# Sampled states moved within the second FFN, and two residuals ahead of their norms

### What does this kernel compute?

```python
def swiglu(x, w_up, w_down):
    gate, up = jnp.split(x @ w_up, 2, axis=-1)
    return (jax.nn.silu(gate) * up) @ w_down

# per layer
hp = layer_norm(ALPHA * hp + 0.5 * swiglu(hp, ffn1_w_up[l], ffn1_w_down[l]), ln1_g[l], ln1_b[l])
...
ms, kbs, vbs, ss = sample_mixers(hs, ...)          # one retention step per sampled token
hp = layer_norm(ALPHA * hp + mp, ln2_g[l], ln2_b[l])
hs = layer_norm(ALPHA * hs + ms, ln2_g[l], ln2_b[l])
hp = layer_norm(ALPHA * hp + 0.5 * swiglu(hp, ffn2_w_up[l], ffn2_w_down[l]), ln3_g[l], ln3_b[l])

# the sampled retention step, per head
#   S_new = gamma * S + k v^T ;  o = S_new^T q ;  then a norm per head, a gate and an output projection
```

### Which lines change?

The second FFN of block 0 now does 8 of the 16 sampled states in its up units, one every seven units from unit 13, and the other 8 one behind each of the eight down projections. The end of the sampled retention (transpose, group norm, gate, transpose back) moves from the last up units there to the up units 3 to 13 of block 1's first FFN. The residuals of tiles 6 and 7 are added right after tile 5's norm, and their norms come behind up units 1 and 4 instead of ahead of unit 0 and behind unit 2. The third token group's first unit is now unit 10 instead of unit 8, because five values of j instead of four run over the first two groups ahead of it; the transposes and casts of tiles 6 and 7 move with that. The change to the units holds for the second FFN of both blocks.

```diff
     else:
-        first = [(j, g) for g in range(2) for j in range(3)] + [(3, 0), (3, 1), (0, 2), (1, 2), (2, 2), (3, 2)]
+        first = [(j, g) for g in range(2) for j in range(3)] + [(3, 0), (3, 1), (4, 0), (4, 1)] + [(j, 2) for j in range(5)]
...
-SMP_AT = {9 + 3 * x: x for x in range(NS)}
-SMP_END = 60
+NSU = 8
+SMP_AT = {13 + 7 * x: x for x in range(NSU)}
+KV_AT = {(5 + 7 * x) // 3: x for x in range(NSU)}
+SMP_END = 3
...
 # TensorE, second FFN
-                    if u == 5:
+                    if u == 6:
                         tr_hT(l6)
-                    if u == 8:
+                    if u == 10:
                         tr_hT(l7)
...
                     up_unit(blk, 1, u)
+                    if blk == 0 and u - 1 in SMP_AT:
+                        smp_state(SMP_AT[u - 1])
+                e.wait_ge(*done("d_wdn", blk, 1, NP2 - 1))
+                for i, t in enumerate(tiles_of(blk, "f2")):
+                    down(blk, 1, t)
                     if blk == 0:
-                        smp_unit(u)
-                e.wait_ge(*done("d_wdn", blk, 1, NP2 - 1))
-                for t in tiles_of(blk, "f2"):
-                    down(blk, 1, t)
+                        smp_state(NSU + i)
...
 # VectorE, second FFN
-                layer_norm(LN_AT[(blk, "m", 6)])
+                add_residual(LN_AT[(blk, "m", 6)])
+                add_residual(LN_AT[(blk, "m", 7)])
                 for u in range(len(up_units(blk, 1))):
-                    if u == 0:
-                        add_residual(LN_AT[(blk, "m", 7)])
-                    if u == 3:
+                    if u == 2:
+                        normalize(LN_AT[(blk, "m", 6)])
+                    if u == 5:
                         normalize(LN_AT[(blk, "m", 7)])
                     gate_up(blk, 1, u)
+                    if blk == 0 and u in SMP_AT:
+                        smp_new(SMP_AT[u])
+                for i, t in enumerate(tiles_of(blk, "f2")):
                     if blk == 0:
-                        smp_unit(u)
-                for t in tiles_of(blk, "f2"):
+                        smp_new(NSU + i)
                     layer_norm(LN_AT[(blk, "f2", t)])
...
 # GpSimd, second FFN
-                    if blk == 0 and 1 <= j - NW <= NS:
-                        smp_kv(j - NW - 1)
+                    if blk == 0 and j - NW in KV_AT:
+                        smp_kv(KV_AT[j - NW])
...
-                for t in tiles_of(blk, "f2"):
+                for i, t in enumerate(tiles_of(blk, "f2")):
+                    if blk == 0:
+                        smp_kv(NSU + i)
                     inv_ln(LN_AT[(blk, "f2", t)])
...
 # sync queue, second FFN
-                    for x in range(NS):
+                    for x in range(NSU):
                         smp_store(x)
-                for t in tiles_of(blk, "f2"):
+                for i, t in enumerate(tiles_of(blk, "f2")):
+                    if blk == 0:
+                        smp_store(NSU + i)
                     put_h(LN_AT[(blk, "f2", t)])
```

More of the change, by code:

```diff
@@ L624, in smp_slot, with smp_state, smp_end @@
                     smp_pv()
[L627 to L634, removed]
+            def smp_state(x):
+                e.wait_ge(*done("s_Sn", x))
+                b = take(("s_so", x), ("s_oT", x))
+                for h in range(4):
+                    ins = e.matmul(ps[:, b, h:h + 1], lhsT=Sp[x % 6][:, h, :], rhs=qkT32[:, h, x:x + 1], start=True, stop=True)
+                ins.then_inc(*mark("s_so", x))
+            def smp_end(u):
                 if u == SMP_END:
@@ L640, in smp_unit @@
                     ins.then_inc(*mark("ri", 0, SMP))
-                if u == SMP_END + 4:
+                if u == SMP_END + 10:
                     e.wait_ge(*done("rg", 0, SMP))
@@ L716, in _ @@
                     up_unit(blk, 0, u)
+                    if blk == 1:
+                        smp_end(u)
                 if blk == 0:
@@ L937, in smp_slot, with ev_state @@
                     e.copy(out=orTs[:, 0:4, :], in_=ps[:, C.bank.get(("s_pv",), 0), 0:64].rearrange("p (b h) -> p h b", h=4)).then_inc(*mark("s_oaT"))
[L939 to L947, removed]
+            def ev_state(x):
+                e.wait_ge(*done("s_so", x))
+                e.copy(out=oTs[:, :, x], in_=ps[:, C.bank.get(("s_so", x), 0), 0:4]).then_inc(*mark("s_oT", x))
             def tail(f, blk):
@@ L982, in _ @@
                     silu(blk, 0, u)
+                    if blk == 1 and u == SMP_END + 3:
+                        group_out(0, SMP)
+                    if blk == 1 and u == SMP_END + 10:
+                        ev_orT(0, SMP)
                 if blk == 0:
@@ L1060, in _ @@
                 for u, (j, g) in enumerate(up_units(blk, 1)):
-                    if u == 2:
-                        cast_hb(l6)
                     if u == 3:
                         ev_hT(l5)
-                    if u == 5:
+                    if u == 4:
+                        cast_hb(l6)
+                    if u == 6:
                         ev_hT(l6)
+                    if u == 7:
                         cast_hb(l7)
-                    if u == 8:
+                    if u == 10:
                         ev_hT(l7)
                     silu(blk, 1, u)
-                    if blk == 0:
-                        smp_unit(u)
+                    if blk == 0 and u - 1 in SMP_AT:
+                        ev_state(SMP_AT[u - 1])
+                if blk == 0:
+                    for x in range(NSU, NS):
+                        ev_state(x)
         @block.vector
@@ L1248, in smp_slot, with smp_new @@
                     e.tensor_scalar(out=p_s[:], in0=p_s[:], scalar1=smS[:, 5:6], scalar2=None, op0=ALU.mult).then_inc(*mark("s_np"))
[L1250 to L1260, removed]
+            def smp_new(x):
+                e.wait_ge(*done("s_kv", x))
+                for h in range(4):
+                    ins = e.scalar_tensor_tensor(out=Sp[x % 6][:, h, :], in0=Sp[x % 6][:, h, :], scalar=float(GAMMAS[h]),
+                                                 in1=vbc[x % 6][:, h, :], op0=ALU.mult, op1=ALU.add)
+                ins.then_inc(*mark("s_Sn", x))
             def tail(f, blk):
@@ L1289, in _ @@
                     gate_up(blk, 0, u)
+                    if blk == 1 and u == SMP_END + 1:
+                        group_stats(0, SMP)
+                    if blk == 1 and u == SMP_END + 2:
+                        group_shift(0, SMP)
                 for t in tl:
@@ L1448, in _ @@
                         e.wait_ge(*done("ln_in", LN_AT[(0, "f2", 7)]))
+                    if blk == 1 and j == NW:
+                        inv_gn(0, SMP)
+                    if blk == 1 and j == NW + 1:
+                        gate_out(0, SMP)
                     load_up(blk, 0, j)
@@ L1454, in _ @@
                     e.wait_ge(*done("su_mm", 3))
+                else:
+                    for x in range(NS - 6, NS):
+                        e.wait_ge(*done("d_ss%d" % (x % 6), x))
                 load_in("wqa", wqa, wqa_d, blk)
@@ L1524, in _ @@
                         load_dn(blk, 1, j - NW)
-                    if blk == 0 and 1 <= j - NW <= NS:
-                        smp_kv(j - NW - 1)
+                    if blk == 0 and j - NW in KV_AT:
+                        smp_kv(KV_AT[j - NW])
                 if blk == 0:
-                    inv_gn(0, SMP)
-                    gate_out(0, SMP)
                     e.wait_ge(*done("up", 0, 1, len(up_units(0, 1)) - 1, 1))
```

### Where does the old version spend its time?

The page is one execution under the profiler, slowest core; times in us unless marked ns, Lnnn a source line. Parts: engine busy times, 40 slices in busy tenths (PEclk is TensorE's granted clock), DMA queues, the critical chain, the costliest instruction groups (busy, mean ns, idle before and its releaser), DMA issues.

```text
span 1546.5 us, 28080 instructions; the slowest of 8 cores (1532.1 to 1546.5 us)
## 1 busy us (share of the span) xinstructions
PE 1442.0 (93%) x9794; PEld 877.6 (57%) x9794; DVE 676.0 (44%) x1250; ACT 431.0 (28%) x939; POOL 396.1 (26%) x451
## 2 busy tenths in 40 slices
PE   6999999988799898799999999999978998999996
PEld 3666545455655566566456666455546555666643
DVE  1222346488544632132552221556883556222355
ACT  1112112477623321111001121125784233211100
POOL 1110112767322221121111100117663231110011
PEclk9999999999999999899999999999999999999998
DMA  9995395122941589971939962721049124893032
GB/s 148 164 188 102 58 187 159 46 63 50 161 86 56 150 196 177 201 169 24 188 136 165 173 111 37 174 95 50 10 86 177 51 83 135 156 174 69 4 109 81
DMA packets 51734, 179.74 MB, mean 116 GB/s; under 512 B 6104, under 2 KB 10616, under 8 KB 49008
## 3 DMA queue, kind: packets, MB, share of 16 engines
q0 software_dynamic: 24224, 102.80, 40.3%
q1 hardware_dynamic: 27376, 75.16, 15.8%
HBM read 250.71 MB, written 32.10 MB: 183 GB/s over the span
## 4 chain that ended last, share of the span: by engine, by line
PE 76%; DMA 9%; DVE 5%; issue 4%; POOL 3%; ACT 3%; DVEq 0%; POOLq 0%; ACTq 0%; SPq 0%
PE ps L429 35%; PE ps L448 20%; PE ps L675 9%; DMA ss<-Sp 5%; PE ps L471 5%; PE ps L697 2%; DMA hT<-xt 1%; DMA wo<-wo 1%; DMA Sp<-st 1%; PE ps L461 1%; DVE mx L1157 1%; DVE hx L1098 1%; PE ps L418 1%; ACT on L902 1%; DVE Ssc L1153 1%
## 5 line engine op out<-in xcount | busy, mean ns | idle before, releaser
L429 PE MATMUL ps<-hT,wup 128*128 128x384 bf16 (+2 forms) x4224 | 634.0, 313 | 22.9 <-DVE hx L1098 9.9
L429 PEld LDWEIGHTS ps<-hT,wup 128*128 128x128 bf16 x4224 | 417.8, 99 | 232.0 <-issue 32.7
L1123 DVE TENSOR_TENSOR actT<-sg,ps 128x384 bf16<-128x384 f32 (+2 forms) x264 | 134.9, 512 | 482.3 <-PE ps L429 480.4
L448 PE MATMUL ps<-wdn,actT 128*128 128x512 bf16 x1408 | 306.4, 379 | 0.0
L836 ACT ACTIVATE sg<-ps 128x384 f32<-128x384 f32 (+2 forms) x264 | 120.6, 458 | 562.2 <-PE ps L429 557.6
L448 PEld LDWEIGHTS ps<-wdn,actT 128*128 128x128 bf16 x1408 | 137.1, 98 | 163.3 <-issue 0.4
L1428 POOL TENSOR_TENSOR mvL<-mvL,cst 128x1 f32<-128x1 f32 (+1 forms) x51 | 74.1, 1453 | 408.2 <-DVE mvL L1112 408.2
L675 PE MATMUL ps<-hT,wpr 128*128 128x384 bf16 (+2 forms) x768 | 129.4, 312 | 3.5 <-DVE gx L1219 3.0
L1098 DVE SCALAR_TENSOR_TENSOR hx<-ps,hx 128x1024 f32<-128x1024 f32 x48 | 58.7, 1224 | 152.1 <-PE ps L448 106.7
L675 PEld LDWEIGHTS ps<-hT,wpr 128*128 128x128 bf16 x768 | 75.2, 99 | 42.5 <-issue 4.8
L1278 DVE SCALAR_TENSOR_TENSOR th<-th,ps 128x384 f32<-128x384 f32 (+2 forms) x96 | 47.0, 511 | 78.8 <-PE ps L675 46.7
(11 more groups left out here) (170 smaller groups left out, 1292.4 us busy)
## 6 DMA issues: line engine op xcount, KB each, us to landing
wup<-f1u POOLq DMA_DIRECT2D x44, 512.0 KB, 14.6
wup<-f2u POOLq DMA_DIRECT2D x44, 512.0 KB, 13.0
h<-hx SPq DMA_DIRECT2D x32, 512.0 KB, 2.8
hx<-h SPq DMA_DIRECT2D x32, 512.0 KB, 3.5
wpr<-wpr POOLq DMA_DIRECT2D x8, 1536.0 KB, 17.4
wdn<-f1d POOLq DMA_DIRECT2D x22, 512.0 KB, 17.0
wdn<-f2d POOLq DMA_DIRECT2D x22, 512.0 KB, 19.0
hx<-xp SPq DMA_DIRECT2D x16, 512.0 KB, 4.5
```

The lines of the kernel that those rows point to most:

```text
L429: ins = e.matmul(ps[:, b, 0:n], lhsT=w[:, kc, hf, :], rhs=hT(kc, col, n), start=(kc == 0), stop=(kc == 7))
L448: ins = e.matmul(ps[0:P, b + dh, :], lhsT=actT[:, j, col:col + P], rhs=wdn[:, j, dh * 512:(dh + 1) * 512], start=(j == 0), stop=(j == NJ - 1))
L1123: e.tensor_tensor(out=actT[:, j, col:col + n], in0=sg[u % 2][:, 0:n], in1=ps[:, C.bank.get(("up", blk, which, u, 1), 0), 0:n], op=ALU.mult ...
```

### How long did it take before?

| | |
|---|---|
| median of 3 runs | 1544.92 us |
| the profiled execution | 1548.0 us, span 1546.5 us |
| core spans | 1532.1 to 1546.5 us |
| TensorE busy | 1442.0 us (93%) |
| VectorE busy | 676.0 us (44%) |
| ScalarE, GpSimd busy | 431.0 us (28%), 396.1 us (26%) |
| chain that ended last | TensorE 76%, DMA 9%, VectorE 5% |

### Did it help?

Change in run time: -1.3%.

The kernel got faster: 1524.76 us (median of 4 runs) against 1545.24 us of the kernel before on the same chip, 20.5 us by the medians. One run of each, 1757.95 us after and 1569.28 us before, fell in a slower state; it counts in these medians but not in the ratio, which is 0.987 (95% interval 0.9855 to 0.9886). So the gain of 1.3% is clear of the noise; it is less than 2%, and whoever counts so small a change as none has the outcome to which the prediction gave a chance of 0.04. The profiled execution took 1524.67 us with a span of 1523.1 us on core 6 (before 1546.5 us, on core 3); the spans of the eight cores go from 1505.8 to 1523.1 us, and their mean fell from 1539.8 to 1513.6 us, by 26.2 us. TensorE is busy for 94% of the span.

A forecast was written before the change was run, and what follows sets the result against it. TensorE, 93% busy, was taken to bound the kernel; state waits 16.1, residual waits 9.9 and clock 10.2 + 3.5 made 39.7 us, less some 5 us left 35 us: 1510 us, range 1502 to 1528.

The forecast's parts named there:

- the outcome to which the prediction gave a chance of 0.04: Whole kernel: the time stays the same; chance 0.04, beside 0.92 for faster and 0.04 for slower.
- Residuals ahead of their norms: Both blocks: the last tile's residual, pulled ahead of a norm, frees its banks some 5 us sooner; most of 9.9 us goes.
- The norms, with little to spare ahead of the third token group: Norms of tiles 6 and 7, ahead of the third token group at unit 10: one reason for taking off some 5 us.
- Six buffers cover the refill at a state every seven units: First block's second FFN: six buffers should cover about 44 us of refill, returning nearly all of 16.1 us of state waits.
- the 5 us taken off: Some 5 us off the 39.7 us gain, for tight norms, fewer banks in flight and unclean ends, leaving 35 us.
- two pairs of banks: Down projections: each has only two pairs of banks in flight instead of four; one reason for the some 5 us off.
- unclean ends: The ends of the new stage will not be clean; one reason for taking off some 5 us.
- clock that was counted as won: Clock gained without the gaps: 10.2 us over the states' 170 us, 3.5 us over 50 us at the second block's transition.
- The way to a slower kernel that the prediction named: Down projections: three state loads each exposed for 16.98 us, sync queue shared with norms, slack lost; about 1560 us, slower 0.04.

The follow-up runs named there:

- light state traffic: The changed kernel with state stores, and state and value loads from the seventh state on, moving 64 of 512 columns; 1534.02 us, 0.9789 of the kernel before on that chip.

### Why was the prediction right and where its size was off?

The way and the range were right: about 1510 us was forecast, within 1502 to 1528, and 1524.76 us was measured. Of the forecast gain of 35 us some 20 came by the medians; the time lies 3 us inside the slow end of the range.

**The main cause.** TensorE bounds the kernel, and it stopped waiting at two places: for residuals (9.9 us to 0.6 us) and for refilled state buffers (16.1 us to 4.7 us). With these gaps somewhat more than half of the time lost to a slowed clock went. Both halves were needed: taking the up and down stages of block 0's second FFN and the up stage of block 1's together, in the mean of the cores, they were 13.9 us shorter with the states moved alone, 17.8 us with the residuals moved alone, and 26.5 us with both, 5.2 us less than the two added up.

**The sum on the slowest core** (core 3 before, core 6 after). State waits 16.1 - 4.7 = 11.4 us, residual waits 9.9 - 0.6 = 9.3 us, new weight waits -5.3 us. Clock: before, 0.06 x 203 us in the up stage and 0.07 x 50 us at the second transition, 15.7 us; after, 0.02 x 175 us and 0.04 x 89 us, 7.1 us; so 8.6 us. Together 24.0 us, and the spans of the profiled executions differ by 1546.5 - 1523.1 = 23.4 us. That they come so close is in part luck: in the rest of the run other waits grew by some 2 us, and the slowed clock cost some 2 us less.

**Residuals ahead of their norms** were sized nearly right. The wait of 4.7 us became 0.4 us, TensorE went on at 528.98 us and not at 533.75 us, and block 1, which has only this half of the change, gained 6.6 us in the mean of the cores; 8.5 us had been counted for it (half of 9.9 us, and 3.5 us of clock). The norms, with little to spare ahead of the third token group, cost nothing: the wait for the transposed tile is 1.5 us with either order.

**Six buffers cover the refill at a state every seven units:** right. GpSimd waited 54.2 us for state loads in block 0's second FFN before, and 1.3 us for a value load after. The state waits that are left are 1.3 us behind VectorE's own updates, and one of 3.3 us that has another cause.

**The step that failed is the 5 us taken off.** The forecast counted all of the state waits, the residual waits and the slowed clock as won, 39.7 us, and took off 5 us for norms with little to spare, two pairs of banks and unclean ends. On the slowest core 39.7 - 24.0 = 15.7 us went, and hardly there: no down projection waited for a bank. 5.3 us are a new wait: up weights, issued when their slot is free, took up to 41.5 us to land, and TensorE now came sooner. The prediction did not look at the weight loads at all. This wait needs three things at once. With the old order of units it was 0 us on all eight cores; with seven eighths of most state transfers left out it was 0 us as well; and with the new order and the full transfers, but the states still every three units, it was 0 us too. There TensorE stood 9.7 to 14.4 us for states and GpSimd sent its weight loads further apart; which of these two kept the weights early was not tried. The full change has the wait on six cores, 2.1 to 5.9 us. So part of what the removed state waits gave came back as weight waits. 4.7 us are state waits that stayed, and 5.1 us are clock that was counted as won (13.7 us) and was only won in part (8.6 us). Most of that was lost again in the down stage, which ran at a clock of 1.00 before and at 0.96 after. The last 0.6 us are residual waits.

**The way to a slower kernel that the prediction named,** state stores in one queue with the norms' stores and reloads, came true on one core of eight in the profiled execution, and small: a tile's store took 18.86 us, its reload 10.24 us, the fifth state behind a down projection came 3.3 us late, and the next projection ran 11.90 us instead of 9.44. That core's down stage took 89.1 us, the other seven 82.4 to 83.9 us. As the metric is the slowest core, this one set the time: the mean of the spans fell by 26.2 us, the longest by 23.4 us. With light state traffic all eight down stages took 82.2 to 83.5 us, so it needs the full state traffic. It is no accident of that one core: with the states moved and the residuals as before, three cores had down stages of 87.0 to 89.4 us. Whether another order in the sync queue alone would do was not tried.

### What carries over to other kernels?

When a stall of the bounding engine is taken away, everything that had been early because of the stall must be costed again: set the lead of each prefetch, from the moment its slot is free to the moment of use, against its time to landing at the pace that is hoped for. Pull the short step that frees a bank (the residual) ahead of the long one that doesn't (the norm). A queue that issues in order and waits for a store before the next reload turns a slow transfer into a late one for all behind it.

### What did the runs show of the hardware?

Transfers issued from two queues slow each other. GpSimd issues the weight loads, the sync queue the states; with most of the state bytes left out, the weight loads' median to landing fell from 30.5 to 36.5 us, by core, to 24.8 to 29.3 us. The Trainium skill, page "DMA: Bandwidth & Descriptors", section "Issuing engines are not separate DMA queues", says that transfers run on the same 16 engines and interleave whoever issues them; the trace agrees, by these numbers.

When the loads are issued matters as much. With four weight slots coming free in a row instead of five, and the full state traffic, the median by core was 23.7 to 30.4 us. With five, but GpSimd standing for states between its weight loads (58 us on one core), it was 14.1 to 17.8 us.

A short stop of TensorE can cost more than itself. Around a wait of 3.3 us the granted clock averaged 0.86 over 25 us, a mix of 1.2 and 2.4 GHz, and the next projection took 2.46 us more. Not every stop does: with a wait of 1.5 us for a transposed tile the clock stayed at 1.00 from 524 to 560 us. The Trainium skill, page "TensorE: Matmul & The Clock Gate", Part 1, says that the clock is gated by how busy TensorE has been; the trace agrees, by these numbers.
